# Norm stages: where the root's table is loaded, a first row in two parts, and a first token tile with a load of its own

## The edit

ScalarE runs a one-element square root (`root_table`) at the end of the stages ahead of each norm stage, and in the program's first block. The first tile's normalized row is written as two halves of 512 columns, and TensorE's first four transpositions wait for the first half alone. In the input stage, the three DMA issues of the states (`state_loads`, ScalarE's queue) go from ahead of the first square to behind the second root. At the start, token tile 0 is loaded by itself and first, and tiles 1 to 4 last, under a semaphore of their own; the loop begins without them, and ScalarE's second square in the input stage waits for them.

```diff
+        x_rest = whole("other_tokens_loaded")
+
+        def root_table():
+            return nc.scalar.activation(stat[:, 151:152], stat[:, 150:151], ACT.Sqrt)
...
-                        pe.wait_ge(hn_ok, i + 1)
+                        pe.wait_ge(hn_ok, i + 2 if i else 1)
...
                         for k in range(8):
+                            if i == 0 and k == 4:
+                                pe.wait_ge(hn_ok, 2)
...
                 square(0)
+                if act_then:
+                    act.wait_ge(x_rest, 16)
                 square(1)
                 root(0)
                 square(2)
                 root(1)
+                if act_then:
+                    act_then(act)
...
-                    nc.vector.scalar_tensor_tensor(out=hn[:, t % 2, :], in0=tokens(t),
-                                                   scalar=stat[:, 32 + t:33 + t], in1=row_gain(t),
-                                                   op0=ALU.mult, op1=ALU.mult).then_inc(hn_ok, 1)
+                    for part in (slice(0, 512), slice(512, D)) if t == 0 else (slice(0, D),):
+                        nc.vector.scalar_tensor_tensor(out=hn[:, t % 2, part], in0=tokens(t)[:, part],
+                                                       scalar=stat[:, 32 + t:33 + t], in1=row_gain(t)[:, part],
+                                                       op0=ALU.mult, op1=ALU.mult).then_inc(hn_ok, 1)
...
-                            act_first=state_loads,
+                            act_then=state_loads,
...
                     nc.scalar.copy(part_sum, ps[:, BANK["11"], :]).then_inc(kept, 1)
+                root_table()
                 act.wait_ge(prm_ld, 32)
...
+                sp.dma_start(x[:, 0:1, :], din["x"][:, 0:1, :]).then_inc(first, 16)
+                sp.dma_start(cst[:, :], din["consts"]).then_inc(first, 16)
+                load_parameters(sp, 0, first)
                 sp.dma_start(pages[:, :], din["pages"]).then_inc(first, 16)
-                sp.dma_start(cst[:, :], din["consts"]).then_inc(first, 16)
-                sp.dma_start(x[:, :, :], din["x"]).then_inc(first, 16)
                 sp.dma_start(gpage[:, :], din["gather"]).then_inc(first, 16)
-                load_parameters(sp, 0, first)
+                sp.dma_start(x[:, 1:TT, :], din["x"][:, 1:TT, :]).then_inc(x_rest, 16)
                 sp.wait_ge(first, 96)
+
+            @block.scalar
+            def _(act):
+                act.wait_ge(one_set, 1)
+                root_table()
...
+                nc.vector.memset(stat[:, 150:151], 1.0).then_inc(one_set, 1)
                 dve.wait_ge(first, 96)
...
-            gemm_stage("out", l, units, load_memory, lambda act: act.wait_ge(mem_ld, 16))
+            gemm_stage("out", l, units, load_memory, lambda act: (root_table(), act.wait_ge(mem_ld, 16)))
...
-            gemm_stage("wo", l, units)
+            gemm_stage("wo", l, units, None, lambda act: root_table())
```

More of the change, by code:

```diff
@@ L379, in norm_gemm_stage @@
         def norm_gemm_stage(stage, l, src, tiles, gain_i, units, needs, act_first=None, act_last=None,
-                            padding=None, ones=None, follow=None, sums=None, memory=0):
+                            padding=None, ones=None, follow=None, sums=None, memory=0, act_then=None):
             ssq, msq, rt, hn_ok, tp, ea, ed, prod = [sem(f"{stage}_{n}") for n in
@@ L2424, in _ @@
                         add_parts(0)
-        first, done = whole("inputs_loaded"), whole("tokens_stored")
+        first, done, one_set = whole("inputs_loaded"), whole("tokens_stored"), whole("one_set")
         with nc.Block() as block:
```

## What the kernel has to compute

```python
def rms_norm(x, g):
    xf = x.astype(jnp.float32)
    y = xf * lax.rsqrt(jnp.mean(xf * xf, axis=-1, keepdims=True) + EPS)
    return (y * g.astype(jnp.float32)).astype(x.dtype)

h = rms_norm(x, norm_mix_g)
x += concat(nsa(h @ w_in), mlstm(h @ w_in)) @ w_out
x += cross_attn(rms_norm(x, norm_xa_g), memory_kv(mem, norm_mem_g))
x += square(relu(rms_norm(x, norm_mlp_g) @ w1)) @ w2
```

## The kernel as it stood

| what | value |
|---|---|
| time, median of 3 runs | 2459.39 us (2456.81 to 2462.53) |
| the profiled execution's own time | 2460.25 us |
| its span | 2458.6 us |
| granted TensorE clock, mean | 0.948 |
| TensorE (PE) busy | 2246.0 us, 91% |
| VectorE (DVE) busy | 1288.7 us, 52% |
| ScalarE (ACT) busy | 452.7 us, 18% |
| ACT table loads at line 468 (root) | 6, of 1283 ns each |
| ACT table loads at line 461 (square) | 2, of 1283 ns each |

### Its profile

One profiled execution on the slowest core, in us unless ns is written; L12 is line 12 of the kernel. 1 busy time (PEld: TensorE's weight loads), 2 busy tenths in 40 slices (PEclk: granted clock), 3 DMA queues, 4 the chain that ended last, 5 costly groups with the idle time before them and its releaser, 6 DMA issues. The chain is left out here.

```text
span 2458.6 us, 32265 instructions
## 1 busy us (share of the span) xinstructions
PE 2246.0 (91%) x10746; PEld 1417.3 (58%) x10746; DVE 1288.7 (52%) x3060; ACT 452.7 (18%) x1080; POOL 153.3 (6%) x277
## 2 busy tenths in 40 slices
PE   6999999998677899999889999999896769999997
PEld 5745768554354788544366457675453448884443
DVE  2534543773355656556535444438633565655564
ACT  2301422461123000000032023215511220000000
POOL 0001112310000000000000011133000000000000
PEclk9999999799888999999989999996998889999999
DMA  5113243325413212344042222423344141123441
GB/s 223 72 60 105 65 129 85 88 85 216 163 52 151 88 69 72 149 150 158 34 159 72 69 96 80 131 84 89 124 160 163 52 170 69 69 103 123 166 167 47
DMA packets 83506, 270.86 MB, mean 110 GB/s; under 512 B 13977, under 2 KB 56282, under 8 KB 70818
## 3 DMA queue, kind: packets, MB, share of 16 engines
q1 hardware_dynamic: 64386, 213.63, 24.3%
q0 software_dynamic: 12544, 41.96, 5.4%
q10 hardware_dynamic: 6432, 13.36, 1.5%
HBM read 256.84 MB, written 20.40 MB: 113 GB/s over the span
## 5 line engine op out<-in xcount | busy, mean ns | idle before, releaser
L355 PE MATMUL ps<-hT,ring 128*128 128x272 f32 x1280 | 305.9, 393 | 0.0
L355 PE MATMUL ps<-ring,hT 128*128 128x512 f32 (+6 forms) x1152 | 303.0, 468 | 2.8 <-ACT ps L461 2.8
L355 PEld LDWEIGHTS ps<-hT,ring 128*128 128x128 f32 x1280 | 243.1, 191 | 50.5 <-issue 0.9
L713 PE MATMUL ps<-ring 128*128 128x256 f32 x1024 | 253.1, 389 | 0.5 <-issue 0.5
L355 PEld LDWEIGHTS ps<-ring,hT 128*128 128x128 f32 (+1 forms) x1152 | 155.1, 164 | 145.6 <-issue 135.5
L713 PEld LDWEIGHTS ps<-ring 128*128 128x128 f32 x1024 | 187.1, 192 | 48.2 <-issue 25.2
L2338 PE MATMUL ps<-hT,hn 128*128 128x512 f32 x384 | 175.6, 593 | 3.0 <-DVE hT L2373 3.0
L2351 ACT COPY scr<-ps 128x512 f32<-128x512 f32 x4 | 2.3, 586 | 836.6 <-PE ps L2338 836.6
L267 POOL DMA_DIRECT2D ring<-in_cx x128 | 68.9, 539 | 1357.5 <-issue 1357.5
L2338 PEld LDWEIGHTS ps<-hT,hn 128*128 128x128 f32 x384 | 72.6, 190 | 95.8 <-issue 89.9
L429 PE MATMUL ps<-cst,hn 128*128 128x128 f32 x272 | 48.5, 344 | 86.6 <-DVE hn L507 86.4
(11 more groups left out here) (415 smaller groups left out, 3342.3 us busy)
## 6 DMA issues: line engine op xcount, KB each, us to landing
ring<-in_wst SPq DMA_DIRECT2D x66, 2048.0 KB, 8.0
ring<-in_cx SPq DMA_DIRECT2D x128, 128.0 KB, 2.0
ring<-in_cx POOLq DMA_DIRECT2D x128, 128.0 KB, 2.3
ring<-in_kx POOLq DMA_DIRECT2D x128, 64.0 KB, 2.1
ring<-in_kx SPq DMA_DIRECT2D x128, 64.0 KB, 1.8
ring<-in_mkv SPq DMA_DIRECT2D x4, 2048.0 KB, 10.5
out_win_s<-in_win SPq DMA_DIRECT2D x16, 508.0 KB, 19.9
ring<-in_cT SPq DMA_DIRECT2D x2, 2048.0 KB, 8.0
```

Of the source, the lines that this page charges most:

```text
L355: ins = nc.tensor.matmul(bank[rows, 0:n], a, b, start=(m < groups), stop=(m >= len(mms) - groups))
L713: ins = nc.tensor.matmul(out, self.w1[:, k, j, :], tok[:, k, :, :, j % 8, :], start=False, stop=(j == J - 1))
```

## Forecast, written ahead of the run

The prediction took ScalarE's and VectorE's chain ahead of the first transposition as the critical path at the six norm heads; 4.0 + 7.3 + 7 = 18 us gained gave 2441 us, range 2434 to 2449.

## On the chip

Faster: a run takes 0.79% less time than it did.

| what | before | after |
|---|---|---|
| time, median | 2460.96 us (4 runs, 2456.81 to 2465.47) | 2439.45 us (4 runs, 2438.71 to 2443.87) |
| ratio | | 0.9921, 95% interval 0.9904 to 0.9939 |
| the profiled execution's own time | 2460.25 us | 2443.87 us |
| its span | 2458.6 us | 2442.2 us |
| granted TensorE clock, mean | 0.948 | 0.950 |

The medians differ by 21.5 us; the ratio makes it 19.4 us (15.0 to 23.6). The busy times of the engines are nearly the same; what shrank is the wait at the heads of the norm stages. Of the waits of TensorE after the change, the first line answers the earlier trace rows: 67.8 us for normalized rows where it was 86.4, the longest 15.5 where it was 23.1. It counts ten waits where there were eight.

A forecast was written before the change was run, and what follows sets the result against it.

The forecast's parts named there:

- the forecast's sum: Over all six norm heads: 4.0 + 7.3 + 7 = 18 us gained, so 2441 us.
- The wait of TensorE for the first row: At the six norm heads: 86.4 us in eight waits; what leaves the chain ahead should leave the time.
- Second layer's input stage: DMA issues and both table loads leave the chain and the row is halved: about 4.0 us gained.
- The padding memset: Second layer's input stage: VectorE's memset holds the root to about 1235.5 us instead of 1238.99, a gain of 3.5 us.
- Memory/query and MLP norms: Only the root's load and the halved row: 1.28 + 0.55 = 1.8 us in each of four, 7.3 us.
- The load: Memory/query and MLP norms: the root's table load leaves the chain, 1.28 us in each of four.
- The halved row: Transpositions start 0.6 us sooner in the second layer's input stage; 0.55 us in each memory/query and MLP norm.
- The start: Program's start: stage opens at about 9 to 10 us, other tokens arrive near 13.5; about 7 us gained.
- The first weights: Program's start: they must land by about 19 us, which looked just possible.
- strongest way to a slower time: Program's start: table loads stay, late tokens delay first products some 15 us, about 2466 us; chance of slower 0.02.
- TensorE runs without gaps behind the heads: Behind the norm heads TensorE has no gaps, so little of the gain was expected to be given back.

## Looking back

### Why the prediction was right, and where a term was off

The time was forecast at 2441 us (range 2434 to 2449) and came out at 2439.45, which is 21.5 us less by the medians and 19.4 (15.0 to 23.6) by the ratio. The main cause is that ScalarE's chain in front of the first normalized row of each norm stage got shorter while TensorE stood waiting for it, and the largest part of it is the table loads: with the root's table loaded early and nothing else changed, the kernel took 2447.00 us against 2459.64, by the ratio 11.1 us less (6.4 to 15.7), and the six heads shortened by 11.3 us. A head is measured here by how much sooner the 17th matmul of its stage starts, without what had been gained ahead of the stage. The new order of the first loads, alone, gave 5.4 us (2.5 to 8.4), all at the first head. The heads of the whole change shortened by 18.1 us; the forecast's sum was 18. That the two agree so closely is luck in part: terms were off both ways, as said below. Measured at the 101st matmul of each stage, the same six leads come to 23.1 us in one trace, and most of what is added stands in the memory/query and MLP stages, where the clock rises after fewer slow products.

- *The wait of TensorE for the first row is the critical path at each head.* Right, though not one for one. TensorE's waits for normalized rows fell from 86.4 to 67.8 us, by 18.6. (Two of the eight waits that the prediction counted, 0.78 us each, were for a third tile's row and not a first one.) Lengthening the wait by two squares in four stages, 9.5 us more of waiting in the trace, made the kernel 6.2 us slower (3.7 to 8.8).
- *Second layer's input stage: 4.0 us.* The first transposition came 4.09 us sooner, and 3.68 were left two tiles later. The padding memset held the root, as forecast: the root followed the mean behind the memset. Of this, 1.2 us came from moving the three DMA issues, as putting them back showed.
- *Memory/query and MLP norms: 7.3 us in four stages.* 1.81, 1.96, 1.52 and 1.96, 7.25 in all. The sum was right by luck, its terms were not. The load was put in at 1.28 us and took 1.40 out of the chain in the first memory/query stage: the root now follows the square's accumulate by 0.10 us where 1.50 lay between them. The halved row was put in too high, as the next point shows. And the clock was left out: behind the shorter wait the first four products of the memory/query stage took 1.72 us in either layer, where they took 2.41 and 2.67 before.
- *The halved row: 0.55 to 0.6 us in each stage.* This is the term that was mis-sized. Alone, the halved rows shortened the six heads by 0.8 us together, not by some 3.3 (the time, 4.2 us less with an interval of 1.0 to 7.6, cannot tell these apart). TensorE begins about 0.5 us sooner and then waits 0.55 us for the second tile's row, since two half rows take 1.42 us for 1.28 and the second row comes behind them. Against the kernel with only the root's table early, the whole change adds next to nothing in the memory/query norms (1.81 for 1.74 and 1.52 for 1.51 us); only the MLP norms keep 0.5 us each (1.96 for 1.42, twice).
- *The start: 7 us.* 7.18. The stage opened at 9.4 us, tiles 1 to 4 were in at 13.2 (forecast 13.5), the second square ended at 14.3. The parts overlap there: the early table, the new order of the loads and the halved row gave 8.3 us one by one and 6.84 together, because ScalarE then waits for tiles 1 to 4. Tile 0's root waits with it only because it stands behind tile 1's square in the program's order.
- *The first weights land just in time.* Right: the first products started at 19.38 us, as the transpositions ended, and the forecast's strongest way to a slower time, a late landing that costs 15 us, did not come about.
- *TensorE runs without gaps behind the heads, so little is given back.* The second half is right in the median; the first is not. In all seven traces the 73rd matmul of an MLP stage starts 6.7 us behind the 72nd, but as this gap did not change its length, it took nothing back. The profiled execution itself lost some 8 us at about half the clock between 379 and 396 us. The changed kernel with the state loads put back first lost as much at the same work of the other layer and nothing at this place, so it is no fixed cost of the change; whether the change makes it more frequent is open.

The Trainium skill, in "ScalarE: Activation LUTs", section "What ACT_TABLE_LOAD costs", states about 1283 ns for the load and, with a drain, about 2.66 us for every switch. The load's 1283 ns agrees with the eight loads of the kernel before; the 2.66 us does not appear at these heads: with a load between them the root followed the square's accumulate by 1.50 us, and by 0.10 without one. The same page, section "Table sets: the hidden batching unit", says that cheap functions (relu, copy, identity, abs) are in every set; the trace shows the same of the square, which after the change runs 34 times with no table load at its line.

### What to carry to other kernels

Where an engine stands idle for a chain of small steps at the head of every stage, take the steps that need no data out of it: a table load into the stage in front, DMA issues behind the chain. Most of what they cost, or all of it, then comes back at each pass (1.40 us of chain for a load of 1.28, and 1.2 us for 1.65 of issues). Splitting a step so that its first half starts the next engine sooner pays only until that engine meets the step behind it: look at the second tile, not the first. When several shortenings act on one head, look for the next arrival that will hold it, here the other tokens at the start, before adding them up; and look whether that arrival holds the head by need or only by the order of the program.

### What the runs showed of the hardware

TensorE's clock rises at different moments behind a wait, and at the memory/query heads it rose sooner behind a shorter one. There TensorE runs 16 transpositions, nearly all at the lower level of 1.2 GHz (granted clock 0.50 in the kernel before and 0.52 with the table early, first layer), and then the first products. The first four products took 1.72 us in all six such heads of the three traces with the root's table early, where TensorE had been idle for 11.6 to 12.4 us; 2.34 to 2.67 us in the six heads of the kernel before, of the start order alone and of the halved rows alone (idle for 13.3 to 13.8 us); 2.94 and 3.00 us with two more squares (idle for 15.9 and 16.0 us). The granted clock of this stretch in the first layer was 1.00 with the table early, 0.71 before and 0.58 with the squares. The other heads show no such order, and what sets the moment was not tested.

TensorE's clock can also fall while it is fully busy. In the changed kernel's trace it ran 24, 8 and 32 products of 64 columns, with other small products between them and one idle gap of 0.26 us ahead; in the second and the third group the same kind of product goes from 0.12 us each (2.99 / 24) to 0.24 and 0.22 (1.92 / 8 and 7.09 / 32), and the mean granted clock from 379 to 396.5 us is 0.55, where 1.00 is the level of 2.4 GHz and 0.50 that of 1.2 GHz. The timeline of TensorE there:

```profile
374.84 0.40 PE L720 MATMUL ps<-cst,scr 1*128 1x65 f32 x2 [0.26 <-issue]
375.17 2.99 PE L725 MATMUL ps<-arena,ring 128*128 128x64 f32 x24
...
379.62 1.92 PE L725 MATMUL ps<-arena,ring 128*128 128x64 f32 x8
...
382.08 7.09 PE L725 MATMUL ps<-arena,ring 128*128 128x64 f32 x32
...
390.25 7.73 PE L725 MATMUL ps<-ring 128*128 128x256 f32 x24
```

The stretch costs 8 us (17.5 us, for 9.5 at clock 1.00 in the kernel before) and comes in some passes and not in others, so single profiled executions of equal work differ by that much, and the leads at the heads are a better measure than the ends. The Trainium skill, in "TensorE: Matmul & The Clock Gate", section "What's actually happening", ties the clock to how busy TensorE has been recently; here it fell with TensorE busy for all 17.50 us of the stretch, and what made it fall was not tested.
